# Last feed-forward stage of the first block with seven block products per slab

**Trace summary.** How to read it: one execution, slowest core, us unless ns; L and a number is a source line. 1 busy time by engine, 2 the same in 40 slices (tenths; PEclk the granted TensorE clock), 3 DMA queues, 4 the chain that set the end, 5 groups by cost and what they waited for, 6 DMA issues and landing times.

```text
span 3241.9 us, 34946 instructions
## 1 busy us (share of the span) xinstructions
PE 3016.5 (93%) x13098; PEld 2009.3 (62%) x13098; DVE 1940.5 (60%) x4473; ACT 644.6 (20%) x1581; POOL 615.3 (19%) x558
## 2 busy tenths in 40 slices
PE   8999999999999999999999888888989988888887
PEld 8958997995976898786685333333448643333322
DVE  7744432776764523210275877777757487777775
ACT  1113121111102223010153111111125321111110
POOL 0010000101001000100012434443421144444442
PEclk9999999999999999999999999999999999999999
DMA  6443223444543323464336999999983599999998
GB/s 232 174 157 128 104 92 129 178 174 156 195 171 141 130 79 115 145 248 154 112 116 237 422 421 418 417 412 414 420 357 119 202 421 421 421 412 416 416 417 351
DMA packets 114937, 830.38 MB, mean 256 GB/s; under 512 B 12880, under 2 KB 13136, under 8 KB 14160
## 3 DMA queue, kind: packets, MB, share of 16 engines
q0 software_dynamic: 73728, 536.90, 40.0%
q1 hardware_dynamic: 39456, 281.29, 24.1%
q10 hardware_dynamic: 1584, 9.95, 0.8%
HBM read 827.05 MB, written 1.05 MB: 255 GB/s over the span
## 4 chain that ended last, share of the span: by engine, by line
PE 65%; DMA 23%; DVE 6%; issue 4%; ACT 1%; POOL 0%; POOLq 0%; DVEq 0%; SPq 0%; ACTq 0%
DMA arena<-table_uv,idx 22%; PE bank L348 11%; PE bank L2444 9%; PE bank L443 9%; PE bank L503 6%; PE bank L701 5%; PE bank L375 4%; PE bank L430 4%; PE bank L937 3%; PE bank L2131 2%; PE bank L2316 2%; DVE arena L3025 1%; PE bank L599 1%; DVE diag L3033 1%; PE bank L2390 1%
## 5 line engine op out<-in xcount | busy, mean ns | idle before, releaser
L2444 PE MATMUL bank<-arena,diag 128*128 128x512 f32 x2048 | 1019.3, 624 | 187.7 <-DVE diag L3033 181.1
L2444 PEld LDWEIGHTS bank<-arena,diag 128*128 128x128 f32 x2048 | 361.5, 193 | 721.2 <-DVE diag L3033 453.3
L3025 DVE CUSTOM_DVE_ANT_0 arena<-arena 128x1024 f32<-128x1024 f32 x512 | 625.6, 1222 | 262.2 <-DMA arena<-table_uv,idx 258.9
L3109 POOL DMA_INDIRECT arena<-table_uv,idx x512 | 542.8, 1060 | 931.3 <-PE bank L2444 717.0
L2681 ACT ACTIVATE dots<-dots 128x1 f32<-128x1 f32 x512 | 103.8, 203 | 1089.9 <-DVE dots L3025 1089.6
L1811 POOL TENSOR_TENSOR x_tok<-arena,ktail 128x1024 f32<-128x1024 f32 (+1 forms) x12 | 27.0, 2251 | 1531.2 <-ACT arena L967 1531.2
L348 PE MATMUL bank<-x,ring 128*128 128x256 f32 x1440 | 316.0, 382 | 0.0
L348 PEld LDWEIGHTS bank<-x,ring 128*128 128x128 f32 x1440 | 275.5, 192 | 39.6 <-issue 1.9
L3033 DVE TENSOR_SCALAR diag<-cst,dots,soft 128x128 f32<-128x128 f32 x512 | 175.9, 344 | 0.0
L701 PE MATMUL bank<-x,ring 128*128 128x256 f32 x768 | 173.1, 379 | 0.0
L701 PEld LDWEIGHTS bank<-x,ring 128*128 128x128 f32 x768 | 143.2, 190 | 18.8 <-issue 1.0
(11 more groups left out here) (556 smaller groups left out, 4064.4 us busy)
## 6 DMA issues: line engine op xcount, KB each, us to landing
ring<-stream SPq DMA_DIRECT2D x258, 1024.0 KB, 4.8
arena<-table_uv,idx POOLq DMA_INDIRECT x512, 13.0
ktail<-ln_rows ACTq DMA_DIRECT2D x6, 1024.0 KB, 5.0
arena<-mem_rows SPq DMA_DIRECT2D x2, 1024.0 KB, 9.7
arena<-stream SPq DMA_DIRECT2D x2, 1024.0 KB, 6.9
sq<-keys ACTq DMA_DIRECT2D x2, 1024.0 KB, 4.7
cst<-consts SPq DMA_DIRECT2D x1, 1547.0 KB, 8.1
cst<-consts SPq DMA_DIRECT2D x1, 1089.0 KB, 14.4
```

Of the source, the lines that this page charges most:

```text
L2444: last = mm(bank[4 + 2 * tt + half][:, :], diag[:, n % DIAGS, :], row_slot(n)[:, D + 512 * half:D + 512 * half + 512], start=(h == 0 and k ...
L3025: v.tensor_tensor_reduce(u, u, tok[:, tt, :], 1.0, 0.0, ALU.mult, ALU.add, dots[:, tt, k:k + 1]).then_inc(u_used.sem, 1)
L3109: g.indirect_dma_start(out=row_slot(n), out_offset=None, in_=peer_uv, in_offset=bass.IndirectOffsetOnAxis(ap=idx[:, h % 2, tt, k:k + 1], a ...
```

**Starting point.**

| what | before |
|---|---|
| time, median of 3 runs | 3241.88 us |
| profiled execution: time, span | 3243.7 us, 3241.9 us |
| PE busy | 3016.5 us (93%) |
| DVE busy | 1940.5 us (60%) |
| ACT busy | 644.6 us (20%) |
| granted TensorE clock, mean | 0.989 |
| in 1359 to 1506 us: PE, DVE, ACT busy | 147.00, 15.02, 19.22 us; 208 GB/s |
| in 800 to 935 us (a stage with seven products): PE, DVE, ACT busy | 133.32, 105.66, 17.37 us; 178 GB/s |

**Task.**

```python
D_MODEL, SEQ, DEPTH, D_FF = 1024, 256, 2, 2816

def layer_norm(x, g, b):
    xf = x.astype(jnp.float32)
    mu = xf.mean(-1, keepdims=True)
    var = jnp.square(xf - mu).mean(-1, keepdims=True)
    return ((xf - mu) * lax.rsqrt(var + LN_EPS) * g + b).astype(x.dtype)

def swiglu(x, w_gu, w_down):
    gate, up = jnp.split(x @ w_gu, 2, axis=-1)
    return (jax.nn.silu(gate) * up) @ w_down
...
def reference(x, mem, ..., mem_2, ...):
    x = first_block(x, mem, ...)       # per layer: ffn1, mixer, ffn2, each x = layer_norm(alpha * x + out)
    return second_block(x, mem_2, ...) # per layer: mixer with memory attention, then 256 gathered expert rows a token
```

**Change tried.** The last stage takes the same routine as the other three. Since the second block's tiles are already in use in part of the memory, its sums go to other places: weight sums of gate/up to two places in turn instead of three, down sums and hidden sums to tiles that are free by then. The hidden sums are formed pair by pair, not for two pairs at once. The end of the stage normalizes with `norm_by_seven` and `last_rows`, and TensorE waits for the scaled first tile before it starts on the second block. Of the second block's loads, the memory rows and parameters stay among the gate/up slabs, and the constants and four slabs are issued after the down slabs 3 to 7. The memory transposes are spread over two slabs (12 and 13), and the zeroing of five tiles over five.

```diff
+EARLY_AFTER = (6, 7) + tuple(range(GU_SLABS + 3, GU_SLABS + 8))
+EARLY_IN_GU = 2
...
-def seven_products(l, f):
-
-    return l < DEPTH - 1 or f == 0
+def last_stage(l, f):
+
+    return l == DEPTH - 1 and f == 1
...
+        last_gu_space = ((by_head(kT), by_head(qT)), (by_head(xaq), by_head(swq)))
+        last_down_space = ((by_tile(Q)[:, 0:HALF], by_tile(Q)[:, HALF:D], by_tile(qkT)[:, 0:HALF], flat_mem[:, 0:HALF]),
+                           tuple(arena[:, n * T:n * T + HALF] for n in (16, 18, 20, 22)),
+                           tuple(flat_x[:, n * HALF:n * HALF + HALF] for n in range(4)))
+        last_x_space = (by_head(z), pad[:, :, :, :].rearrange("p a b t -> p (a b t)"))
+        last_h_space = (hid[:, FC * T:FC * T + HALF], by_head(o_sw)[:, 0:HALF], by_head(o_sw)[:, HALF:D])
+        last_r_space = (by_head(kmem), vmem[:, :, :].rearrange("p a n -> p (a n)"))
+        last_p_space = tuple(hid[:, n * HALF:n * HALF + HALF] for n in range(3))
...
+        def weight_sum(s, i, q):
+
+            if last_stage(*s) and i >= GU_SLABS:
+                return last_down_space[(i - GU_SLABS) % 3][q - 1]
+            space = last_gu_space[i % 2] if last_stage(*s) else t_space[i % 3]
+            return space[(q - 1) // 2][:, (q - 1) % 2 * HALF:(q - 1) % 2 * HALF + HALF]
...
-                early = n - ((DEPTH - 1) * SLABS + FFN2_AT[DEPTH - 1] + 6)
-                if 0 <= early < EARLY_LOADS:
-                    if early == 0:
+                early = n - ((DEPTH - 1) * SLABS + FFN2_AT[DEPTH - 1])
+                if early in EARLY_AFTER:
+                    i = EARLY_AFTER.index(early)
+                    if i == 0:
                         sp.wait_ge(slab_done.sem, slab_done.at(DEPTH - 1, FFN2_AT[DEPTH - 1]))
-                    during_last(sp, early)
+                    if i == EARLY_IN_GU:
+                        sp.wait_ge(hid_ready.sem, hid_ready.at(DEPTH - 1, 2 * FC))
+                    during_last(sp, i)
...
+                    if last_stage(l, f):
+                        during_last(pe, j)
...
-                    pe.wait_ge(hs_ready.sem, hs_ready.at(l, 6 * f + w // 2 + 1))
+                    pe.wait_ge(hs_ready.sem, hs_ready.at(l, 6 * f + (w if last_stage(l, f) else w // 2) + 1))
...
-                to_channels(l, 2 * f, 0, y)
-
-            def ffn(l, f, at):
-                for j in range(GU_SLABS):
-                    w = slab(l, at + j)
-                    out = bank[j % BANKS]
-                    if j > 0:
-                        pe.wait_ge(hid_ready.sem, hid_ready.at(l, f * FC + j - BANKS + 1))
-                        two_tiles(out, w, x).then_inc(slab_done.sem, 1)
-                    else:
-                        n = 2 * f - 1
-                        for tt in range(TT):
-                            if tt == 1:
-                                to_channels(l, n, 1, y)
-                            x_waits(l, n, tt)
-                            for half in range(2):
-                                for k in range(KC):
-                                    last = mm(out[:, half * T + tt * P:half * T + tt * P + P], w[:, half * KC + k, :],
-                                              x[:, k, tt * P:tt * P + P], start=(k == 0), stop=(k == KC - 1))
-                        last.then_inc(slab_done.sem, 1)
-                    during_last(pe, j)
-
-                def ready(k):
-                    pe.wait_ge(hid_ready.sem, hid_ready.at(l, f * FC + k + 1))
-
-                by_rows(l, 2 * f, hidden, FC, at + GU_SLABS, ready)
+                if last_stage(l, f):
+                    pe.wait_ge(z_dve.sem, z_dve.at(l, 2 * 2 + 1))
+                else:
+                    to_channels(l, 2 * f, 0, y)
...
-                if seven_products(l, 1):
+                if l < DEPTH - 1:
                     next_keys(0)
-                    ffn_by_seven(l, 1, FFN2_AT[l])
+                ffn_by_seven(l, 1, FFN2_AT[l])
+                if l < DEPTH - 1:
                     next_keys(1)
-                else:
-                    ffn(l, 1, FFN2_AT[l])
...
+            def one_pair_sums(l, f, w):
+
+                dve.wait_ge(hid_ready.sem, hid_ready.at(l, f * FC + (2 if w == 0 else FC)))
+                if w >= 3:
+                    dve.wait_ge(slab_done.sem, slab_done.at(l, FFN2_AT[l] + GU_SLABS + w - 1))
+                a11, a12 = hidden[:, 2 * w, 0:P], hidden[:, 2 * w + 1, 0:P]
+                a21, a22 = hidden[:, 2 * w, P:T], hidden[:, 2 * w + 1, P:T]
+                s1, s2, s3, s4 = (hidden_sum((l, f), w, q) for q in range(1, 5))
+                step.did(v.tensor_tensor(s1, a21, a22, ALU.add))
+                step.did(v.tensor_tensor(s3, a11, a21, ALU.subtract))
+                dve.wait_ge(step.sem, step.n - 1)
+                step.did(v.tensor_tensor(s2, s1, a11, ALU.subtract))
+                step.join()
+                v.tensor_tensor(s4, a12, s2, ALU.subtract).then_inc(hs_ready.sem, 1)
...
+                    if last_stage(l, f):
+                        if j == 3:
+                            one_pair_sums(l, f, 0)
+                        during_last(dve, j)
+                    elif j % 4 == 3 or j == GU_SLABS - 1:
                         pair_sums(l, f, j // 4)
                     if l == 0 and f == 0:
                         memory_norm(j)
+                if last_stage(l, f):
+                    one_pair_sums(l, f, 1)
                 for i in range(GU_SLABS + 2, W_SLABS):
+                    if last_stage(l, f):
+                        one_pair_sums(l, f, i - GU_SLABS)
                     weight_sums(l, f, at, i)
 
             def norm_by_seven(l, n, before_last=None):
+
+                final = last_stage(l, n // 2)
+                p1_sum, u2_sum, u3_sum = product_sums((l, n // 2))
...
+                if final:
+                    last_rows(0)
+                else:
+                    by_channel(l, n, 0, x, gain, shift)
                 done(7)
                 from_x(1, 0, acc(4))
                 plus(1, 0, u3_sum)
...
-                by_channel(l, n, 1, x, gain, shift)
+                if final:
+                    last_rows(1)
+                else:
+                    by_channel(l, n, 1, x, gain, shift)
...
-            def ffn(l, f, at):
-                for j in range(GU_SLABS):
-                    dve.wait_ge(silu_ready.sem, silu_ready.at(l, f * FC + j + 1))
-                    v.scalar_tensor_tensor(hidden[:, j, :], silu_sb[:, j % BANKS, :], 0.5, bank[j % BANKS][:, T:2 * T], ALU.mult,
-                                           ALU.mult).then_inc(hid_ready.sem, 1)
-                    during_last(dve, j)
...
-                if seven_products(l, 1):
-                    norm(l, 1, OUT_AT + OUT_SLABS, lambda: weight_sums(l, 1, FFN2_AT[l], 0))
-                    ffn_by_seven(l, 1, FFN2_AT[l])
-                    norm_by_seven(l, 2, lambda: weight_sums(l + 1, 0, FFN1_AT[l + 1], 0))
-                else:
-                    norm(l, 1, OUT_AT + OUT_SLABS)
-                    ffn(l, 1, FFN2_AT[l])
-                    norm(l, 2, SLABS)
+                norm(l, 1, OUT_AT + OUT_SLABS, lambda: weight_sums(l, 1, FFN2_AT[l], 0))
+                ffn_by_seven(l, 1, FFN2_AT[l])
+                norm_by_seven(l, 2, (lambda: weight_sums(l + 1, 0, FFN1_AT[l + 1], 0)) if l < DEPTH - 1 else None)
...
         def mem_tensor(pe, j):
-            if j != MEM2_T_AT:
-                if j == GU_SLABS - 1:
-                    pe.wait_ge(mem_copied, 2)
-                return
-            pe.wait_ge(mem_scaled, TT)
-            for tt in range(TT):
+            tt = j - MEM2_T_AT
+            if 0 <= tt < TT:
+                pe.wait_ge(mem_scaled, tt + 1)
+                if tt > 0:
+                    pe.wait_ge(mem_copied, 2 * tt)
                 for c in range(KC):
-                    last = nc.tensor.transpose(bank[3 + 2 * tt + c // 4][:, (c % 4) * P:(c % 4) * P + P],
+                    last = nc.tensor.transpose(bank[3 + c // 4][:, (c % 4) * P:(c % 4) * P + P],
                                                tok[:, tt, c * P:c * P + P], first_ident)
                 last.then_inc(mem_t, 1)
+            if j == GU_SLABS - 1:
+                pe.wait_ge(mem_copied, 2 * TT)
...
+            zeros = (cpad, spad, pp, dvz, mvz)
+            if 0 <= j - MEM2_AT + len(zeros) < len(zeros):
+                v.memset(zeros[j - MEM2_AT + len(zeros)][:], 0.0)
+            if j == MEM2_AT - 1:
                 v.memset(eps[:, 1:2], 0.0)
                 v.memset(eps[:, 0:1], EPS2).then_inc(zeroed, 1)
-            if j == MEM2_AT:
+            if j == MEM2_AT + 1:
                 for tt in range(TT):
                     dve.wait_ge(mem_std, tt + 1)
                     v.tensor_scalar(tok[:, tt, :], tok[:, tt, :], ss[:, tt, 2:3], None, ALU.mult).then_inc(mem_scaled, 1)
-            if j == MEM2_T_AT:
-                for tt in range(TT):
-                    dve.wait_ge(mem_t, tt + 1)
```

(96 more changed lines are left out.)

2 lines of the change are left out of this document (removed).

**Predicted.** The prediction took TensorE to bound the stage, busy 147.00 of 147 us. Its terms summed as 3241.9 - 15.6 - 9.4 + 4.4 + 2 = 3223.3 us, range 3218 to 3230.

**After the run.** About level: a run takes 0.44% less time than it did.

The changed kernel takes 3229.48 us (median of 5 runs, 3228.38 to 3230.05), the kernel before in the same runs 3243.1 us (3241.27 to 3247.08). The ratio is 0.9956, with a 95% interval of 0.9945 to 0.9967: 13.6 us less. The prediction was 3223.3 us, range 3218 to 3230.

What follows compares the result with a forecast made beforehand.

Steps and rivals of the forecast that it cites:

- TensorE bounds this stage, so work taken off it comes off the time: Last stage: TensorE busy 147.00 of 147 us, so removed work should shorten the time if VectorE keeps up.
- Gate/up falls by 15.6 us, as in a stage of layer 0, with the same opening: Last stage's gate/up: 156.9 us becomes 141.3, from a seven-product stage's 139.5 plus memory transposes; 15.6 us less.
- Down falls by 9.4 us: Last stage's down products: 75.53 us becomes 66.09, 9.4 less.
- The end gives back about 4.4 us, as VectorE begins the last half tile late: Stage end: late half tile and one more addition of about 0.7 us make TensorE wait; 4.4 us in the sum.
- ScalarE's memory statistics cost about 2 us: Around slabs 10 to 12: about 7 us of ScalarE work delays VectorE's sums and first memory transposes, about 2 us.
- The loads among the down slabs make no one wait: Constants and slabs loaded among the down slabs have some 12 us of ring ahead, so no wait expected.
- The strongest way to the other side: Late down slabs cost 22 us, two-place weight sums some 10, giving 3255 us; any slower outcome had chance 0.02.

**Why the direction was right and the gain five microseconds short.**

- **Main cause.** The kernel is faster because TensorE bounds this stage, busy for 147.00 of 147 us in its steady part, and now has seven products a slab instead of eight. Two thirds of the gain lie in the gate/up slabs: 156.9 us became 147.1. With seven products there and the plain down slabs and normalization put back, the kernel took 3234.2 us against 3242.7 before, 8.4 us less. The down slabs fell from 75.53 to 66.22 us, but their longer end gives 4.8 of these 9.3 us back.
- **"TensorE bounds this stage, so work taken off it comes off the time": right.** In the steady part a gate/up slab takes 6.26 us instead of 6.91, VectorE keeps up, and the chain of waits stays on TensorE.
- **"Gate/up falls by 15.6 us, as in a stage of layer 0, with the same opening": wrong in the opening, by 5.0 us, and the main error.** In layer 0 the products with slab 1's weight sums start 11.7 us after the first product (584.03 to 595.71), in the changed stage 16.65 us. In layer 0, 6.91 us of key projection for the next layer lie between the output projection and the first gate/up product, and VectorE starts slab 0's weight sums 3.6 us ahead of that product. The last layer has no such projection: the sums start 3.0 us behind the first product and stand on the path, ahead of the copies of the second token tile. Two of them run beside GpSimd's row operations and take 2.84 and 2.73 us instead of 0.69 each. In layer 0 two of them are stretched as well, to 2.84 and 2.83 us, but they start early enough that TensorE waits only 0.19 us for the sums of slab 1. With GpSimd's operations cut to 8 columns the opening was 2.3 us shorter; with the transposes moved ahead of slab 1 as well, 3.2 us shorter, and the kernel took 3226.3 us. What is then left, 1.7 us, is about TensorE's wait of 1.70 us for the normalization of the second tile, which in layer 0 falls into the key projection as well. Moving the transposes alone gained nothing, so TensorE's wait of 2.6 us for slab 1 is not what set the opening. That the missing projection is the reason rests on comparing the two stages in the traces; no run put other work in its place.
- **"Down falls by 9.4 us": right,** 9.3 measured.
- **"The end gives back about 4.4 us, as VectorE begins the last half tile late": right in place; that the size fits is partly luck.** The end gave back 4.8. The forecast's rows give a wait of 4.0 us (the half tile begun 3.3 us late, and 0.7 for one more addition); the sum took 4.4, which no row gives. Measured, VectorE began it 2.4 us later than before, the addition took 0.7, and TensorE waited 3.06 us. Behind the wait TensorE ran at half its clock (0.50) for some 3 us, which the forecast did not have and which cost another 1.7: the values projection took 5.14 us instead of 3.46. With the wait filled by repeated products the clock stayed up and it took 3.46 us. With GpSimd's row operations there cut to 8 columns the wait was 1.16 us and the end 16.9 us long instead of 20.5 (15.8 before the change, with these operations uncut).
- **"ScalarE's memory statistics cost about 2 us": mis-sized.** They cost 0.6 us: the first memory transposes wait that long for VectorE, and the sums of the next slabs still come in time.
- **"The loads among the down slabs make no one wait": right.** A slab takes 7.3 us to land there, and TensorE waits for none.
- The strongest way to the other side (late slabs among the down products, weight sums in two places instead of three, 3255 us) did not happen: TensorE has no wait for either in the steady part.
- In numbers: 5.0 us more at the opening, 1.4 less at the memory statistics and 0.4 more at the end make 4 of the some 5 us between the forecast gain of 18.6 and the measured 13.6. In the profiled executions another 0.8 us lies behind the changed stage. No cause is shown for it: the same code there takes up to 3.9 us more in one profiled execution than in another. So the time of 3229.5 us came out at the upper edge of the range, 0.5 us inside it, with the error of the opening partly made up by the memory statistics.

**What to carry to other kernels.**

A stage's time is not carried over from a twin without looking at what runs just ahead of each: the same routine hid its preparation behind a projection in one layer and had it on the path in the other. When an engine is given work that it has time for on average, look at the two ends of the stage, where the pipeline is empty and its work stands in series. And what a wait costs TensorE can be more than the wait: here a gap of 3.06 us was followed by slower products that cost another 1.7.

**What the runs showed of the hardware.**

- VectorE's additions of two SBUF tensors (128x512 float32) take 0.69 us alone and 2.84 and 2.73 us beside GpSimd's 128x1024 additions, which themselves take 2.88 and 2.68 us instead of 2.35. A group of four VectorE operations of 128x128 that read PSUM takes 1.36 us beside GpSimd (in the kernel before, at 1353.57 us) and 1.36 us without it (at 1355.88 with GpSimd's operations cut). At the end of the stage even the scaling of one SBUF tensor (128x512) takes 1.30 us beside GpSimd and 0.49 without it.
- The granted clock of TensorE fell from 1.00 to 0.50 (2.4 to 1.2 GHz) behind idle times of 2.58, 2.73 and 3.06 us, and not behind ones of 1.70, 2.39 and 2.44 us. The fall can begin a microsecond or more after the idle time ended, when the engine was busy again (idle until 1571.90, clock 0.98 until 1573 and 0.50 then), and lasted some 3 us. The Trainium skill, TensorE: Matmul & The Clock Gate, section "What's actually happening", says that the gate follows how busy the array has been lately; by that the traces agree, and filling the wait kept the clock at 1.00.
